# A hybrid RG-LRU, attention and PEER block: where the eight g_attn slabs are used and the eight out slabs are issued

## What was changed

All eight g_attn slabs are used ahead of tile 7 (before: two ahead of it, four between the gates of tiles 6 and 7, two behind them). Four o_attn slabs take the place between the gates, and four follow. SyncE issues all eight out slabs ahead of the o_lru slabs (before: four ahead, four behind).

```diff
-AHEAD = [("out", i) for i in range(4)]
+AHEAD = [("out", i) for i in range(8)]
 ISSUE_ORDER = [key for key in SLAB_ORDER if key not in AHEAD]
 ISSUE_ORDER[ISSUE_ORDER.index(("o_lru", 0)):ISSUE_ORDER.index(("o_lru", 0))] = AHEAD
...
             folded("g_lru", own, second_half)
-            folded("g_attn", own, range(2))
+            folded("g_attn", own)
             pe.wait_ge(probs_ready, 1)
...
             lru_gates(6)
-            folded("g_attn", own, range(2, 6))
+            pe.wait_ge(ya_ready, 1)
+            folded("o_attn", lambda k: ya_t[:, k, :], first_half)
             lru_gates(7)
-            folded("g_attn", own, range(6, KB))
-            pe.wait_ge(ya_ready, 1)
-            folded("o_attn", lambda k: ya_t[:, k, :])
+            folded("o_attn", lambda k: ya_t[:, k, :], second_half)
```

## The computation

```python
xn = rmsnorm(h, norm_mix_g)
proj = xn @ w_in + b_in
lru_x, lru_g, q, k, v, g_lru, g_attn = split(proj)
y_lru  = rglru_branch(lru_x, lru_g, ...)      # conv, two gates, scan over 512 positions, times gelu(lru_g)
y_attn = sliding_window_attention(q, k, v, attn_sinks)
merged = sigmoid(g_lru) * (y_lru @ w_o_lru) + sigmoid(g_attn) * (y_attn @ w_o_attn)
h = h + merged @ w_out
hn = rmsnorm(h, norm_ffn_g)
h = h + peer_ffn(hn, peer_w_q, ...)           # product keys pick 8 x 16 rows of u_emb and of v_emb per position
```

## The kernel as it stood

| | |
|---|---|
| median of 3 runs | 377.99 us (377.37 to 378.78) |
| the profiled execution, time | 377.83 us |
| its span, slowest of 8 cores | 376.0 us (370.4 to 376.0) |
| TensorE busy | 254.5 us (68%) |
| VectorE busy | 223.8 us (60%) |
| ScalarE busy | 109.7 us (29%) |
| DMA, whole span | 115.85 MB, mean 308 GB/s |
| DMA at 90 to 95 us, 95 to 100 us | 220 GB/s, 252 GB/s |
| DMA at 110 to 115, 115 to 120, 120 to 125 us | 342, 335, 342 GB/s |
| DMA at 150 to 155 us; 200 to 360 us | 338 GB/s; 317 GB/s |
| TensorE granted clock, 100 to 120 us; 125 to 160 us; 200 to 360 us | 1.00; 0.81; 0.65 |

### Profiler output for the unedited kernel

One profiled execution on the slowest core, in us unless ns is written; L12 is line 12 of the kernel. 1 busy time (PEld: TensorE's weight loads), 2 busy tenths in 40 slices (PEclk: granted clock), 3 DMA queues, 4 the chain that ended last, 5 costly groups with the idle time before them and its releaser, 6 DMA issues.

```text
span 376.0 us, 3682 instructions; the slowest of 8 cores (370.4 to 376.0 us)
## 1 busy us (share of the span) xinstructions
PE 254.5 (68%) x1250; PEld 117.0 (31%) x1250; DVE 223.8 (60%) x516; ACT 109.7 (29%) x176; POOL 138.3 (37%) x132
## 2 busy tenths in 40 slices
PE   8899999999999799965605705706508227136096
PEld 3584555555634456851101101101002001011031
DVE  1597598959898525789563078472199560731630
ACT  4752589596599303361100001100001100000000
POOL 0000000000000000687776466576475675647730
PEclk9999999999999888875855765655656859659569
DMA  6999999999999999999999999999999999999991
GB/s 161 299 329 337 326 332 310 329 329 291 256 338 337 333 338 311 341 307 315 315 317 332 287 307 305 324 335 316 329 300 313 326 323 325 335 307 302 312 343 53
DMA packets 32584, 115.85 MB, mean 308 GB/s; under 512 B 3626, under 2 KB 3884, under 8 KB 32434
## 3 DMA queue, kind: packets, MB, share of 16 engines
q0 software_dynamic: 18432, 67.12, 55.3%
q1 hardware_dynamic: 14132, 48.49, 40.2%
HBM read 115.33 MB, written 0.26 MB: 307 GB/s over the span
## 4 chain that ended last, share of the span: by engine, by line
DMA 37%; PE 33%; issue 12%; POOL 10%; ACT 5%; DVE 2%; POOLq 0%; DVEq 0%; ACTq 0%
DMA ring<-u_emb,expert 15%; PE bank L1187 7%; PE bank L1209 6%; DMA ring<-v_emb,expert 6%; DMA rows_early<-v_emb,expert 6%; POOL rows_in L442 5%; DMA rows_in<-v_emb,expert 4%; DMA rows_wide<-u_emb,expert 4%; PE bank L1328 4%; PE bank L1163 3%; DMA rows_in<-u_emb,expert 3%; POOL rows_early L442 3%; PE bank L1232 2%; PE bank L1198 2%; PE bank L1222 2%
## 5 line engine op out<-in xcount | busy, mean ns | idle before, releaser
L442 POOL DMA_INDIRECT rows_in<-u_emb,expert x21 | 21.7, 1031 | 161.0 <-DVE expert L1018 151.0
L1432 PE MATMUL bank<-ring,w_sel 128*64 128x512 f32 x100 | 35.5, 840 | 48.9 <-DVE w_sel L1120 28.1
L1106 DVE CUSTOM_DVE_ANT_0 ring<-ring,x_wide 128x1024 f32<-128x1024 f32 x26 | 31.9, 1225 | 49.3 <-DMA ring<-u_emb,expert 48.7
L622 ACT ACTIVATE acts<-dots 128x8 f32<-128x8 f32 x8 | 1.7, 209 | 158.8 <-DVEq L1109 158.8
L1432 PE MATMUL bank<-rows_early,w_sel 128*64 128x512 f32 x64 | 21.1, 777 | 31.0 <-DVE w_sel L1120 26.8
L1432 PE MATMUL bank<-rows_in,w_sel 128*64 128x512 f32 x76 | 24.6, 773 | 22.1 <-DVE w_sel L1120 19.4
L442 POOL DMA_INDIRECT ring<-v_emb,expert x25 | 30.2, 1210 | 12.8 <-issue 6.1
L442 POOL DMA_INDIRECT ring<-u_emb,expert x26 | 24.3, 936 | 22.7 <-DMA ring<-v_emb,expert 12.0
L1106 DVE CUSTOM_DVE_ANT_0 rows_in<-rows_in,x_wide 128x1024 f32<-128x1024 f32 x21 | 25.4, 1224 | 11.5 <-DMA rows_in<-u_emb,expert 11.2
L1432 PEld LDWEIGHTS bank<-ring,w_sel 128*64 128x64 f32 x100 | 7.8, 179 | 76.2 <-DVE w_sel L1120 45.9
L1209 PE MATMUL bank<-ring,xg_near 128*64 128x512 f32 x128 | 29.2, 598 | 0.0
(11 more groups left out here) (269 smaller groups left out, 473.3 us busy)
## 6 DMA issues: line engine op xcount, KB each, us to landing
ring<-slabs SPq DMA_DIRECT2D x75, 512.0 KB, 15.7
rows_early<-slabs SPq DMA_DIRECT2D x8, 512.0 KB, 11.4
ib<-x_t SPq DMA_DIRECT2D x8, 256.0 KB, 7.9
keys<-sub_keys SPq DMA_DIRECT2D x1, 1024.0 KB, 11.1
gw<-gates_w SPq DMA_DIRECT2D x1, 512.0 KB, 16.4
rows_wide<-slabs SPq DMA_DIRECT2D x1, 512.0 KB, 8.4
ring<-u_emb,expert POOLq DMA_INDIRECT x26, 13.1
ring<-v_emb,expert POOLq DMA_INDIRECT x25, 12.7
```

The costliest lines, as they stand in the source:

```text
L442: pool.indirect_dma_start(rows_of(i), None, (u_emb, v_emb)[table], bass.IndirectOffsetOnAxis(expert[:, r, GROUPS * h2 + g:GROUPS * h2 + g ...
L1106: v.tensor_tensor_reduce(slot, slot, x_wide[:], 1.0, 0.0, ALU.mult, ALU.add, dots[:, batch % 2, g:g + 1]).then_inc(dot_done, 1)
L1432: last = mm(bank[OUT_BANK][OWN * h:OWN * (h + 1), :], w_sel[:, batch % 2, g, :], rows_of(i)[:, HALF * h:HALF * (h + 1)], start=(batch == 0 ...
```

## On the chip

The edit cost 1.9% of the run time.

| | before | after |
|---|---|---|
| median of 10 runs | 378.63 us (377.37 to 380.24) | 388.12 us (384.09 to 401.43) |
| ratio after to before | | 1.0191 (95% interval 1.0148 to 1.0235) |
| the profiled execution, time; span | 377.83 us; 376.0 us | 386.27 us; 384.5 us |
| mean span of the 8 cores in it | 373.2 us | 379.0 us |

So 1.0191 x 378.63 = 385.9 us is the time to hold against the forecast: the change costs 7.2 us (5.6 to 8.9 by the interval).

What follows compares the result with a forecast made beforehand. The prediction took the chain from tile 7 through ScalarE and VectorE to y_t as the bound: 5.4 us later, less 1.0 us for DMA, so a loss near 4.4 us and 382.4 us, range 379.9 to 384.6.

Steps and rivals of the forecast that it cites:

- this step: Ahead of tile 7: six g_attn slabs on TensorE start tile 7 and both engines' chain about 5.4 us later.
- Nothing given back in the chain: Tile 7 to y_t: ScalarE and VectorE work in order, so nothing in the chain gets shorter.
- The wait: TensorE at the chain's end: less work behind tile 7 lengthens its wait for y_t to about 7 us from 1.93.
- Behind y_t: From y_t through o_lru, out and queries to the first gather: the delay carries on, with no extra cost priced.
- The credit on the DMA side: Earlier out slabs win back 1.5 us at 95 to 103 us; slab traffic left at the gathers may reduce the 5.4 us loss.
- The idle DMA at 125 us: Before the x_own load, which moves from 120.53 to about 126 us: some 3 to 4 us of idle DMA.

## Looking back

### Why the prediction missed in size, though not in direction

**What the forecast was.** Slower, 382.4 us (379.9 to 384.6). Measured: 7.2 us slower, 385.9 us by the ratio, outside the range.

**The main cause.** Six g_attn slabs of TensorE work moved ahead of the last recurrence tile (tile 7), and ScalarE's and VectorE's chain behind that tile ends in y_t, which sets when everything after it starts. Twelve matmuls of no use, as long as those of the six slabs, at this place, with nothing else changed, gave a ratio of 1.0175 (1.0114 to 1.0236); the change itself has 1.0191 (1.0148 to 1.0235). y_t's second half came 5.0 us later in the change and 5.2 us with those matmuls. The prediction named this step at 5.4 us, from the four and the two slabs' durations; it held within 0.4 us. What isn't shown is that all of the 7.2 us comes by this way. With only TensorE's order changed, and the DMA issues as before, y_t came 5.1 us later and two executions lost 2.4 and 4.3 us; with only the issue order changed the kernel lost 1.7 us.

**Nothing given back in the chain.** The prediction said that both engines work in order and that TensorE's lighter load behind tile 7 would only lengthen its wait. Right: the chain from the gates of tile 6 to y_t kept its length, 20.96 us before and after. The wait was sized wrong, though: not about 7 us, but 2.0 to 4.9 us for y_t on the eight cores, as TensorE now also stood idle earlier in the stretch.

**Behind y_t.** Failed: the forecast carried the 5.4 us on to the end as if the work behind y_t kept its length, a term put at nothing. The first gather came 6.3 us later, not 5.0, because on cores 2 to 7 TensorE's granted clock fell from 1.00 to 0.50 (1.2 GHz) when y_t came or just behind it, and the first 24 matmuls took 4.24 us on core 3 instead of 2.81. The prediction even named the longer idle time and put no price on it. With six matmuls of no use added in those waits to the changed kernel, y_t to the first gather was 22.9 us again on all eight cores, against 24.4 to 24.6 on those six (22.9 before the change). The length of the wait isn't the whole story: with the twelve matmuls ahead of tile 7 TensorE waited 1.94 us, as in the kernel before, and the clock fell behind y_t on seven of eight cores. What it did before in each case, and why that differs, stays open.

**The credit on the DMA side.** Failed: 1 us was taken off, because earlier out slabs would fill a shortfall at 95 to 103 us and slab traffic would still be there at the first gather. By 125 us the change had moved 38.32 MB per core against 38.34: nothing won, at 95 to 103 us either. The idle DMA at 125 us was foreseen at 3 to 4 us; it measured 0.92 MB, 2.9 us at 320 GB/s. From 155 to 200 us another 0.57 MB fell behind, mostly on cores 0, 1 and 3 (256, 259 and 282 GB/s at 155 to 175 us; 319, 301 and 311 before). On cores 0 and 1 the slabs were all in by about 159 us, when only the first gathers had been issued (from 157.4 us on). Both holes come with the later tile 7. With TensorE's new order and the old issue order the DMA falls to 146 GB/s at 105 to 110 us on core 3, and the kernel is 1.52 MB behind at 135 us; with both, it falls to 231 GB/s at 125 to 130 us on core 7 and is 0.92 MB behind. By 200 us the two stand at 1.44 and 1.34 MB: the issue order moves the hole and makes it smaller, but what it won is gone before the gathers are well under way.

**The slowest core.** Missing from the forecast altogether. On cores 5 and 7 the second expert choice came so late that the DMA stood still (2 GB/s at 215 to 220 us on core 7), and the slowest core lay 5.5 us above the mean of the cores instead of 2.8. TensorE was starting its query and key matmuls one by one behind the first gathers. Between 150 and 235 us its matmuls on cores 4 to 7 stood idle for 21.8 to 32.1 us with nothing that the profile shows to wait for (16.7 to 21.3 us of it ahead of query and key matmuls), against 4.8 to 6.6 before. With three gathers in flight instead of eight it was 1.3 to 1.7 us. The crawl comes with the late tile 7 rather than with the issue order: 7.8 to 20.2 us with the twelve matmuls of no use, 10.8 to 29.6 with only TensorE's order changed, 5.3 to 7.9 with only the issue order changed. That TensorE waited for its instructions is inferred: they come over the same DMA engines, in a few packets of 16 KB, and the crawl starts at nearly the same matmul before and after (on cores 5 and 7 behind the 36th of 64 and the 35th, on cores 4 and 6 behind the 46th and the 44th and 42nd). The Trainium skill, "Runtime: NRT & Kernel Launch", "Instruction fetch mechanics", says that each engine's instructions are refilled in blocks of 16 KiB over a DMA queue of its own and that this is mostly hidden; the packet size agrees, and "mostly hidden" doesn't on these four cores, if the inference is right. Why the crawl lasts longer with a late tile 7, and why cores 0 to 3 don't show it, wasn't tried.

**Does it add up?** The forecast's sum was 5.4 us less 1.0. Measured were 5.0 us at y_t, 1.3 us more behind it as a mean of the cores, and no credit: 6.3 us at the first gather, of which 5.8 us reached the mean span. The slowest core adds 2.7 us in the profiled execution, 8.5 us in all, and less than that in the typical one (4.0 us above the mean of the cores over six executions of the change, 3.1 over thirteen of the kernel before).

What each term is worth at the end isn't settled. With the six small fillers in the waits y_t still came 5.1 us later and the first gather 4.2 us later, yet the ratio was 1.0056 (1.0023 to 1.0088), which is 2.1 us. Their trace shows the 1.5 us of the clock on the stretch behind y_t. The rest of the distance to 1.0191 has three candidates, and no experiment separates them: shorter crawls (3.7 to 17.9 us) with no core's DMA dry at 200 to 235 us, the slower kernel before that this ratio is taken to (381.31 us, where the change was measured against 378.63), and the clock of that kernel before, which as a mean of the span was under 0.81 in 56 of 80 readings of a core (ten executions of eight cores) and in none of 64 with the fillers. The fillers weren't tried in the kernel before.

The change of the issue order alone, at 1.0045 (1.0018 to 1.0072), has o_lru slabs landing late, which the full change doesn't.

### What to carry to other kernels

Work on an engine that looks like the bottleneck by busy share may still be free where it stands; ask what waits for the end of the next block, and don't put such work ahead of the block that two other engines wait for. When a delay makes TensorE idle longer, price the clock it comes back with. Where the DMA is full to the end, keep a ledger of bytes: it shows at which time of the trace the loss arises, and here that what the earlier issues had won by 135 us was gone by 200 us.

### What was not expected of the hardware

- Behind a wait of 1.93 to 1.95 us for y_t the granted clock fell to 0.50 on seven of eight cores in the kernel with twelve matmuls ahead of tile 7, and stayed at 1.00 on six of eight in the kernel before.
- A deep queue of gathers slows TensorE's matmul issue on cores 4 to 7: 21.8 to 32.1 us of idle time between 150 and 235 us at eight in flight, 1.3 to 1.7 us at three, where the DMA is less loaded too. The same three in flight cost the kernel about 3% against the full change (ratios of 1.0486 and 1.0191 to the kernel before), since the DMA moved only 215 to 240 GB/s.
